# A hybrid decoder layer on eight cores: the rounded high part of each weight chunk comes by a second, converting DMA instead of a cast on an engine

## The chip, the cores and the metric

One Trainium2 chip, eight NeuronCores, one kernel launch. Every core runs the same program and computes 128 of the 1,024 output rows. Times are device microseconds of the slowest core. The cores do not exchange data; each reads its own copy of the inputs from HBM.

## The reference, cut to what matters

The layer is one block of a parallel-branch decoder, in float32:

```python
h = rms_norm(x, norm_in)                       # x: (1024, 1024)
proj = h @ w_in                                # 8,264 columns, cut into qa ka va za qi ki wi qb fb ib gb qc zc gates
oa = dsa_attention(qa, ka, va, qi, ki, wi)     # indexer scores -> causal top-256 -> attention with ALiBi
ob = hgrn2_recurrence(silu(qb), fb, ib, lb)    # gated linear recurrence, 4 heads
mkv = rms_norm(mem, norm_mem) @ w_mem_kv
oc = memory_attention(qc, kc, vc)              # 256 memory tokens
ys = einsum('bsnc,ncd->bsnd', branches, w_branch)
merged = sum over n of sigmoid(gates_n) * ys_n
return x + merged @ w_out
```

Every weight product is taken to nearly float32 precision with float32r operands (a rounded float32 type that TensorE multiplies faster). A weight `w` is split into a high part `w_hi` (w rounded to float32r) and a low part `w_lo = w - w_hi`, the left operand likewise, and three products are summed: hi*hi, hi*lo and lo*hi.

## The kernel before, in words

The weights are cut on the host into 97 chunks of [128 x 1024] float32 (512 KB each), in the order in which TensorE uses them. Two rings in SBUF hold them: `raw` (seven places; the low part `w_lo` lies in the same bytes) and `w_hi` (seven places). A chunk takes the same place number in both. A place becomes free when the last product that reads it is done, that is when semaphore `proj_done` has reached the count of that job plus one (`HI_AFTER[c]`, `RAW_AFTER[c]`). A job is one projection, such as `("qc", 0)`, which reads four chunks, or `("fb", 1)`, which reads one. All chunks of a job come free together.

A chunk passes four stages:

- SP (SyncE) waits for the place and issues the load from HBM (L452, `raw<-in_w`). SP also loads the ten row tiles of x and of the memory tokens (L458), the two gain rows (L462) and the parameters (L473), and issues all of this in one order.
- The high part: DVE for the 47 chunks in the set `HI_DVE` (L854, a copy with conversion), ACT for the other 50 (L615, an activation with the function Copy).
- The low part: DVE for the 56 chunks in `LO_DVE` (L860), Pool for the other 41 (L506).
- TensorE reads both in three products (L1152, L1153, L1154).

The whole program is a written list of steps, `timeline()`, which every engine walks through in the same order: `("rows", a)` normalises and transposes a row tile, `("job", kind, n)` is a projection, and steps such as `("level", l)`, `("kturn", h)` or `("attend", h)` belong to the recurrence and the attention. `SPLIT_AT[c]` is the step at which the splits of chunk c stand in the order of DVE, ACT and Pool: one step behind the job that frees its place, moved by the table `LAG`. TensorE may run projections ahead of their step as filling (`FILL`), but only of chunks whose split step has been passed. DVE puts the 32 rounds of the top-256 search (L901 and L902) between its other work from the step `causal` on, and must have finished them at the step `("qaturn",)`, before the attention.

Each engine works strictly in its own order, so a wait holds everything behind it on that engine. Step 4 is job `("qc", 0)`, step 11 job `("kc", 1)`, step 17 `bounds`, behind job `("vc", 0)`; step 85 is `state`. The split steps of the first seven chunks lie in the steps 0 to 3.

Of the kernel before, what the change touches and what calls it, by code (L numbers as in the profile page):

```python
# [68 lines left out]
HI_DVE = {0, 1, 2, 3, 4, 5, 6, 7, 8, 9, 10, 11, 12, 13, 16, 18, 19, 21, 24, 25, 27, 29, 30, 33, 37, 43, 47, 50, 52,  # L69
          55, 60, 63, 67, 72, 73, 74, 75, 76, 77, 83, 86, 87, 91, 93, 94, 95, 96}  # L70


LAG = {"br": 2, "fb": 2, "ka": 3, ("br", (2, 0)): 4, ("fb", 1): 0, ("gate", (1, 1)): 0, ("ib", (0, 7)): 5,
       ("ka", 1): -6, ("ka", 2): -2, ("ka", 3): -3, ("qa", 0): -2, ("qc", 0): 2, ("vc", 1): -1, ("za", 0): 2}

# [116 lines left out]
def hybrid_layer(nc, x, mem, params_in, gains_in, w, out):  # L192
# [29 lines left out]
    assert SPLIT_AT == sorted(SPLIT_AT)  # L222

# [18 lines left out]
    with ExitStack() as ctx:  # L242
# [174 lines left out]
        def hi_by_dve(c):  # L417

            return c in HI_DVE

# [8 lines left out]
        def high_part(c):  # L429

            mine = sum(hi_by_dve(i) == hi_by_dve(c) for i in range(c + 1))
            return (sem("w_hi_dve" if hi_by_dve(c) else "w_hi_act"), mine)
# [58 lines left out]
        def _(pool):  # L491
# [9 lines left out]
            def lo(c):  # L501
                if lo_by_dve(c):
                    return
                lows[0] += 1
                pool.wait_ge(*high_part(c))
                pool.tensor_tensor(w_lo[:, RAW_AT[c], :], raw[:, RAW_AT[c], :], w_hi[:, HI_AT[c], :].bitcast(F32),  # L506
                                   ALU.subtract).then_inc(sem("w_lo_pool"), 1)

            link(pool.memset(ident[:], 0.0))
# [7 lines left out]
            pool.wait_ge(sem("consts"), 1)  # L517
            link(pool.memset(reset[:], 1.0))
# [61 lines left out]
            for at, step in enumerate(TL):  # L580
                for c in chunks_at(at):
                    lo(c)
# [17 lines left out]
        def _(act):  # L600
# [6 lines left out]

            def hi(c):
                if hi_by_dve(c):
                    return  # L610
                act.wait_ge(*loaded(c))
                if HI_AFTER[c] >= 0:

                    act.wait_ge(sem("proj_done"), HI_AFTER[c] + 1)
                act.activation(w_hi[:, HI_AT[c], :], raw[:, RAW_AT[c], :], ACT.Copy).then_inc(sem("w_hi_act"), 1)  # L615
# [44 lines left out]
            def job(at, kind, n):  # L660
# [10 lines left out]
                elif kind in ("qc", "kc", "qa"):  # L671
# [3 lines left out]
                    for c in chunks_at(at):  # L675
                        hi(c)
# [47 lines left out]
            for at, step in enumerate(TL):  # L724
# [89 lines left out]
                if step[1:2] not in SPLIT_WITHIN:  # L814
                    for c in chunks_at(at):
                        hi(c)


        @block.vector
        def _(dve):  # L820
# [26 lines left out]
            def hi(c):  # L847
                if not hi_by_dve(c):
                    return
                dve.wait_ge(*loaded(c))  # L850
                if HI_AFTER[c] >= 0:

                    dve.wait_ge(sem("proj_done"), HI_AFTER[c] + 1)
                dve.tensor_copy(w_hi[:, HI_AT[c], :], raw[:, RAW_AT[c], :]).then_inc(sem("w_hi_dve"), 1)  # L854

            def lo(c):
                if not lo_by_dve(c):
                    return
                dve.wait_ge(*high_part(c))
                dve.tensor_tensor(w_lo[:, RAW_AT[c], :], raw[:, RAW_AT[c], :], w_hi[:, HI_AT[c], :].bitcast(F32),  # L860
                                  ALU.subtract).then_inc(sem("w_lo_dve"), 1)
# [50 lines left out]
            def head_norm(dst, src, squares, n, chunks=()):  # L912
# [4 lines left out]
                for c in chunks:  # L917
                    hi(c)
                    lo(c)
# [101 lines left out]
            for at, step in enumerate(TL):  # L1021
                if step[0] == "rows":
                    for c in chunks_at(at):
                        hi(c)
                        lo(c)
# [116 lines left out]
                if step[0] != "rows" and step[1:2] not in SPLIT_WITHIN:  # L1142
                    for c in chunks_at(at):
                        hi(c)
                        lo(c)
# [363 lines left out]
```

## Time and profile before

| what | value |
|---|---|
| runs of before, us | 509.08 and 500.01, median 504.55 |
| the profiled execution, us | 499.06 |
| span of its slowest core (core 3), us | 497.3 |
| spans of the eight cores, us | 487.3 to 497.3 |
| TensorE clock granted to core 3, mean | 0.945 of full speed |
| TensorE, DVE, ACT, Pool busy, us | 426.8, 373.1, 215.7, 158.4 |
| data moved by DMA on core 3 | 58.63 MB, 118 GB/s on average |

The profile is that of core 3. The span runs from its first to its last instruction; the profiled execution took 1.8 us more than that. Busy times of TensorE are modelled from pipelined instructions, so that a busy TensorE isn't one at its peak rate. Matmuls (PE) and weight loads (PEld) are separate rows.

### The profile page before, as it was taken

To read this page: it belongs to the slowest core of one execution; us is meant where nothing else is said; L and a number is where in the kernel's file an instruction comes from. 1 tells how busy PE (TensorE), PEld (TensorE's weight loads), DVE (VectorE), ACT (ScalarE), POOL (GpSimd) and SP (SyncE) were. 2 spreads that over 40 slices of the span, in tenths; PEclk is the share of its full clock that TensorE was granted. 3 is DMA by queue.
4 is the path that set the end of the run, shared out by engine and by line. 5 is a ranking of instruction groups with operands and counts; after the bars stand their busy time and mean duration, and the time that the engine had idled before them with its cause. 6 is when DMAs were issued, how large, how long until landed. Compare 5 with 4: busy or idle time off the path is not lost.

```text
span 497.3 us, 6021 instructions; the slowest of 8 cores (487.3 to 497.3 us)
## 1 busy us (share of the span) xinstructions
PE 426.8 (86%) x2348; PEld 366.0 (74%) x2348; DVE 373.1 (75%) x429; ACT 215.7 (43%) x281; POOL 158.4 (32%) x115
## 2 busy tenths in 40 slices
PE   0567985999799979999989999999899799968766
PEld 0455773888688859899978899997587678847554
DVE  1797895626678888999997879998634958685594
ACT  2464643241476757313115532353439157572510
POOL 1331604104210574613217433812111202044450
PEclk9987999898899998999989999999899989997779
DMA  8957628132104132020244144433035115162043
GB/s 177 334 173 250 179 69 242 60 101 111 43 28 183 44 109 104 1 86 0 86 147 146 48 170 169 154 128 100 0 88 209 43 24 231 42 230 109 5 165 127
DMA packets 16300, 58.63 MB, mean 118 GB/s; under 512 B 1936, under 2 KB 1936, under 8 KB 16272
## 3 DMA queue, kind: packets, MB, share of 16 engines
q1 hardware_dynamic: 16272, 58.25, 34.6%
q8 instruction: 19, 0.31, 0.3%
q14 instruction: 9, 0.07, 0.0%
HBM read 57.72 MB, written 0.52 MB: 117 GB/s over the span
## 4 chain that ended last, share of the span: by engine, by line
PE 42%; DVE 30%; DMA 9%; ACT 7%; issue 7%; SPq 2%; POOL 1%; ACTq 0%; DVEq 0%
PE pj L1152 11%; PE pj L1153 10%; PE pj L1154 10%; DMA raw<-in_w 6%; DVE w_hi L854 5%; DVE w_lo L860 4%; DVE score L902 4%; DVE m L901 4%; DMA xt<-in_x 3%; PE px L1276 3%; PE px L1462 2%; SPq L452 1%; DVE bb L976 1%; PE px L1444 1%; ACT w_hi L615 1%
## 5 line engine op out<-in xcount | busy, mean ns | idle before, releaser
L506 POOL TENSOR_TENSOR w_lo<-raw,w_hi 128x1024 fp32r<-128x1024 f32 x41 | 108.8, 2664 | 268.7 <-ACT w_hi L615 158.7
L1152 PE MATMUL pj<-w_hi,h_hi 128*128 128x256 f32 (+1 forms) x360 | 117.5, 326 | 9.2 <-DVE h_lo L843 4.1
L1153 PE MATMUL pj<-w_lo,h_hi 128*128 128x256 f32 (+1 forms) x360 | 114.3, 317 | 0.0
L1154 PE MATMUL pj<-w_hi,h_lo 128*128 128x256 f32 (+1 forms) x360 | 113.9, 316 | 0.0
L860 DVE TENSOR_TENSOR w_lo<-raw,w_hi 128x1024 fp32r<-128x1024 f32 x56 | 92.1, 1652 | 23.1 <-ACT w_hi L615 22.0
L1152 PEld LDWEIGHTS pj<-w_hi,h_hi 128*128 128x128 f32 x360 | 69.6, 193 | 15.8 <-DVE h_lo L843 4.5
L1154 PEld LDWEIGHTS pj<-w_hi,h_lo 128*128 128x128 f32 x360 | 69.4, 193 | 4.5
L1153 PEld LDWEIGHTS pj<-w_lo,h_hi 128*128 128x128 f32 x360 | 69.6, 193 | 3.9 <-issue 0.2
L615 ACT ACTIVATE w_hi<-raw 128x1024 fp32r<-128x1024 f32 x50 | 51.1, 1053 | 31.3 <-DMA raw<-in_w 31.2
L1152 PE MATMUL pj<-h_hi,w_hi 128*128 128x512 f32 x144 | 59.4, 413 | 2.1 <-POOL w_lo L506 2.1
L854 DVE CAST w_hi<-raw 128x1024 fp32r<-128x1024 f32 x47 | 50.1, 1076 | 10.5 <-DMA raw<-in_w 8.3
L1154 PE MATMUL pj<-h_hi,w_lo 128*128 128x512 f32 x144 | 57.0, 396 | 0.0
L1153 PE MATMUL pj<-h_lo,w_hi 128*128 128x512 f32 x144 | 56.9, 395 | 0.0
L901 DVE MAX8 m<-score 128x8 f32<-128x1024 f32 x32 | 39.1, 1221 | 0.5
L902 DVE MATCH_REPLACE8 score<-m,score 128x1024 f32<-128x1024 f32 x32 | 38.7, 1209 | 0.0
L1152 PEld LDWEIGHTS pj<-h_hi,w_hi 128*128 128x128 f32 x144 | 27.7, 193 | 8.8 <-issue 3.2
L1153 PEld LDWEIGHTS pj<-h_lo,w_hi 128*128 128x128 f32 x144 | 27.8, 193 | 6.2 <-issue 0.8
L1154 PEld LDWEIGHTS pj<-h_hi,w_lo 128*128 128x128 f32 x144 | 27.6, 191 | 6.0
L1276 PE MATMUL px<-ident,xt 128*128 128x128 f32 x80 | 13.3, 321 | 18.1 <-DVE xt L835 18.0
L1276 PEld LDWEIGHTS px<-ident,xt 128*128 128x128 f32 x80 | 11.1, 166 | 20.7 <-issue 11.8
L835 DVE SCALAR_TENSOR_TENSOR xt<-xt,ssq,gain_rows 128x1024 f32<-128x1024 f32 x10 | 12.8, 1278 | 10.7 <-DMA gain_rows<-in_gains 10.2
L721 ACT ACTIVATE pr<-pr,amin 128x1024 f32<-128x1024 f32 x8 | 9.2, 1150 | 26.2 <-DVE amin L1017 26.2
(227 smaller groups left out, 694.2 us busy)
## 6 DMA issues: line engine op xcount, KB each, us to landing
raw<-in_w SPq DMA_DIRECT2D x97, 512.0 KB, 5.7
xt<-in_x SPq DMA_DIRECT2D x8, 512.0 KB, 7.4
gain_rows<-in_gains SPq DMA_DIRECT2D x2, 512.0 KB, 10.5
xt<-in_mem SPq DMA_DIRECT2D x2, 512.0 KB, 13.0
xo<-in_x SPq DMA_DIRECT2D x1, 512.0 KB, 4.2
out<-xo SPq DMA_DIRECT2D x2, 256.0 KB, 2.1
params<-in_params SPq DMA_DIRECT2D x1, 42.5 KB, 13.4
```

Of the source, the lines that this page charges most:

```text
L506: pool.tensor_tensor(w_lo[:, RAW_AT[c], :], raw[:, RAW_AT[c], :], w_hi[:, HI_AT[c], :].bitcast(F32), ALU.subtract).then_inc(sem("w_lo_pool ...
L615: act.activation(w_hi[:, HI_AT[c], :], raw[:, RAW_AT[c], :], ACT.Copy).then_inc(sem("w_hi_act"), 1)
L835: dve.scalar_tensor_tensor(out=t[:], in0=t[:], scalar=ssq[:, a:a + 1], in1=gain_rows[gain][:], op0=ALU.mult, op1=ALU.mult).then_inc(sem("h ...
L854: dve.tensor_copy(w_hi[:, HI_AT[c], :], raw[:, RAW_AT[c], :]).then_inc(sem("w_hi_dve"), 1)
L860: dve.tensor_tensor(w_lo[:, RAW_AT[c], :], raw[:, RAW_AT[c], :], w_hi[:, HI_AT[c], :].bitcast(F32), ALU.subtract).then_inc(sem("w_lo_dve"), 1)
L901: link(dve.max(m8[:], score[:]))
L902: link(dve.match_replace(score[:], m8[:], score[:], TAKEN))
L1152: pe.matmul(o, a_hi, b_hi, start=first, stop=False)
L1153: pe.matmul(o, a_hi, b_lo, start=False, stop=False)
L1154: return pe.matmul(o, a_lo, b_hi, start=False, stop=last)
L1276: last = pe.transpose(dst[:, i * P:(i + 1) * P], src[:, i * P:(i + 1) * P], ident[:])
L1462: last = pe.matmul(px[h % 2][:, 0:A_DIM + 1], pt[h % 2][:, i * P:(i + 1) * P], va[:, i, h, :], start=i == 0, stop=i == NT - 1)
```

## The change: what it does

The casts on DVE and ACT are gone, and with them the set `HI_DVE`. Pool issues for every chunk a second DMA from the same bytes in HBM straight into `w_hi`, whose type is float32r, so that the DMA converts. Each place of the `w_hi` ring has a semaphore of its own, which counts 16 for each DMA. The first two of these DMAs are Pool's first instructions, the next five stand behind its constants, and the others stand at step `HIGH_AT[c]`, the step of the job that frees the place (or the split step where that is earlier), ahead of Pool's low parts of that step, behind a wait on `proj_done`. DVE and Pool now wait, ahead of each low part, for both transfers.

```diff
+EARLY = 0
+    HIGH_AT = [min(STEP[HI_AFTER[c]] + EARLY, SPLIT_AT[c]) if c >= RING else -1 for c in range(NCH)]
...
         def high_part(c):
-            mine = sum(hi_by_dve(i) == hi_by_dve(c) for i in range(c + 1))
-            return (sem("w_hi_dve" if hi_by_dve(c) else "w_hi_act"), mine)
+            return (sem(f"w_hi_in{HI_AT[c]}"), 16 * HI_AT[:c + 1].count(HI_AT[c]))
...
     (Pool)
+            def high(c):
+                if HI_AFTER[c] >= 0:
+                    pool.wait_ge(sem("proj_done"), HI_AFTER[c] + 1)
+                pool.dma_start(w_hi[:, HI_AT[c], :], w[c]).then_inc(sem(f"w_hi_in{HI_AT[c]}"), 16)
+            high(0)
+            high(1)
...
+            for c in range(2, RING):
+                high(c)
...
             for at, step in enumerate(TL):
+                for c in range(RING, NCH):
+                    if HIGH_AT[c] == at:
+                        high(c)
                 for c in chunks_at(at):
                     lo(c)
...
     (Pool and DVE, in lo(c))
+                pool.wait_ge(*loaded(c))
                 pool.wait_ge(*high_part(c))
...
     (ACT: hi(c) and its calls are gone)
-                act.wait_ge(*loaded(c))
-                act.activation(w_hi[:, HI_AT[c], :], raw[:, RAW_AT[c], :], ACT.Copy).then_inc(sem("w_hi_act"), 1)
     (DVE: hi(c) and its calls are gone)
-                dve.wait_ge(*loaded(c))
-                dve.tensor_copy(w_hi[:, HI_AT[c], :], raw[:, RAW_AT[c], :]).then_inc(sem("w_hi_dve"), 1)
```

## Rows read from the trace of the kernel before

**Rows 1.** The profile's page: the span in 40 slices, DMA engines busy and GB/s; queue; chain

```profile
DMA  8957628132104132020244144433035115162043
GB/s 177 334 173 250 179 69 242 60 101 111 43 28 183 44 109 104 1 86 0 86 147 146 48 170 169 154 128 100 0 88 209 43 24 231 42 230 109 5 165 127
...
q1 hardware_dynamic: 16272, 58.25, 34.6%
...
PE 42%; DVE 30%; DMA 9%; ACT 7%; issue 7%; SPq 2%; POOL 1%; ACTq 0%; DVEq 0%
```

**Rows 2.** Busy time in stretches of 12.5 us; last columns: clock, DMA share, GB/s

```profile
12.50:25.00 12.50, 7.26 (x25) 5.51 (x23) 8.90 (x8) 5.59 (x12) 4.55 (x2) 1.00 0.99 333
...
75.00:87.50 12.50, 6.28 (x26) 4.22 (x24) 7.32 (x12) 5.23 (x6) 5.73 (x9) 1.00 0.83 246
```

**Rows 3.** The same from 100 to 350 us and of one part: PE, PEld, DVE, ACT, POOL

```profile
100.00:350.00 250.00, 235.88 (x1486) 212.82 (x1484) 210.25 (x249) 106.59 (x136) 91.18 (x58) 0.97 0.27 97
200.00:250.00 50.00, 47.91 (x384) 46.51 (x382) 49.13 (x62) 12.38 (x27) 16.32 (x16) 1.00 0.12 43
```

**Rows 4.** Groups of instructions of the splits: busy us, mean ns, idle before

```profile
L506 POOL TENSOR_TENSOR w_lo<-raw,w_hi 128x1024 fp32r<-128x1024 f32 x41 | 108.8, 2664 | 268.7 <-ACT w_hi L615 158.7
L860 DVE TENSOR_TENSOR w_lo<-raw,w_hi 128x1024 fp32r<-128x1024 f32 x56 | 92.1, 1652 | 23.1 <-ACT w_hi L615 22.0
L615 ACT ACTIVATE w_hi<-raw 128x1024 fp32r<-128x1024 f32 x50 | 51.1, 1053 | 31.3 <-DMA raw<-in_w 31.2
L854 DVE CAST w_hi<-raw 128x1024 fp32r<-128x1024 f32 x47 | 50.1, 1076 | 10.5 <-DMA raw<-in_w 8.3
```

**Rows 5.** Instructions on the tile raw: shortest, median, longest in ns

```profile
L854 DVE CAST w_hi<-raw x47: 677/687/3017, 11.6 to 489.9; 128x1024 fp32r<-128x1024 f32 x47
```

**Rows 6.** DVE's casts alone (L854), in stretches of 50 us

```profile
0.00:50.00 50.00, 10.66 (x11) 0.90 0.78 232
50.00:100.00 50.00, 5.17 (x8) 0.97 0.45 137
...
250.00:300.00 50.00, 9.52 (x5) 0.97 0.35 127
```

**Rows 7.** DMA issues: KB each, median us from issue to landing

```profile
raw<-in_w SPq DMA_DIRECT2D x97, 512.0 KB, 5.7
...
gain_rows<-in_gains SPq DMA_DIRECT2D x2, 512.0 KB, 10.5
```

**Rows 8.** The chain that ended last, in order of time: start, us, what

```profile
27.58 1.21 DVE w_hi L854 x2
...
47.53 2.60 DVE w_hi L854
...
71.66 10.27 DMA raw<-in_w
81.95 1.07 ACT w_hi L615
...
470.05 2.89 DVE w_hi L854
```

**Rows 9.** Timeline of SP, DVE and PE around the chunk loaded at 55.25 us

```profile
55.25 1.75 SPq L452 DMA_DIRECT2D raw<-in_w  x4
61.71 0.68 DVE L854 CAST w_hi<-raw 128x1024 fp32r<-128x1024 f32 x1
62.43 1.22 DVE L860 TENSOR_TENSOR w_lo<-raw,w_hi 128x1024 fp32r<-128x1024 f32 x1
63.71 0.50 PE L1152 MATMUL pj<-w_hi,mem_hi 128*128 128x512 f32 x1 [2.03 <-DVE w_lo L860]
```

**Rows 10.** Timeline of Pool between 248 and 302 us

```profile
262.71 9.93 POOL L506 TENSOR_TENSOR w_lo<-raw,w_hi 128x1024 fp32r<-128x1024 f32 x4 [11.44 <-ACT w_hi L615]
```

**Rows 11.** Timeline around the last chunk: SP, then DVE

```profile
486.49 0.33 SPq L452 DMA_DIRECT2D raw<-in_w  x1
489.85 0.70 DVE L854 CAST w_hi<-raw 128x1024 fp32r<-128x1024 f32 x1 [1.54 <-DMA raw<-in_w]
```

More of the change, by code:

```diff
@@ L67 @@
           96}
-HI_DVE = {0, 1, 2, 3, 4, 5, 6, 7, 8, 9, 10, 11, 12, 13, 16, 18, 19, 21, 24, 25, 27, 29, 30, 33, 37, 43, 47, 50, 52,
-          55, 60, 63, 67, 72, 73, 74, 75, 76, 77, 83, 86, 87, 91, 93, 94, 95, 96}
 LAG = {"br": 2, "fb": 2, "ka": 3, ("br", (2, 0)): 4, ("fb", 1): 0, ("gate", (1, 1)): 0, ("ib", (0, 7)): 5,
        ("ka", 1): -6, ("ka", 2): -2, ("ka", 3): -3, ("qa", 0): -2, ("qc", 0): 2, ("vc", 1): -1, ("za", 0): 2}
+EARLY = 0
 ROWS = [OWN] + [NT + m for m in range(NTM)] + list(range(OWN))
@@ L415, in by_tile @@
             return t[:].rearrange("p (k t) -> p k t", t=P)
-        def hi_by_dve(c):
-            return c in HI_DVE
         def lo_by_dve(c):
@@ L606, in link @@
                 act.wait_ge(sem("act_chain"), chain[0])
-            def hi(c):
-                if hi_by_dve(c):
-                    return
-                act.wait_ge(*loaded(c))
-                if HI_AFTER[c] >= 0:
-                    act.wait_ge(sem("proj_done"), HI_AFTER[c] + 1)
-                act.activation(w_hi[:, HI_AT[c], :], raw[:, RAW_AT[c], :], ACT.Copy).then_inc(sem("w_hi_act"), 1)
             def rsqrt(dst, src, scale=1.0):
@@ L674, in job @@
                     head_squares((sqa[:, 0:WID] if kind == "qa" else sq[:, 0:WID]), ps)
-                    for c in chunks_at(at):
-                        hi(c)
                     head_rms(A_HEADS if kind == "qa" else NH, A_DIM if kind == "qa" else P)
@@ L813, in _ @@
                     act.activation(m_hi[:, 4 * hf:4 * hf + 4, :], heads(px[1][:, HALVES[hf]], 4), ACT.Copy).then_inc(sem("m_hi"), 1)
-                if step[1:2] not in SPLIT_WITHIN:
-                    for c in chunks_at(at):
-                        hi(c)
         @block.vector
@@ L845, in rows_step @@
                     scale(1)
-            def hi(c):
-                if not hi_by_dve(c):
-                    return
-                dve.wait_ge(*loaded(c))
-                if HI_AFTER[c] >= 0:
-                    dve.wait_ge(sem("proj_done"), HI_AFTER[c] + 1)
-                dve.tensor_copy(w_hi[:, HI_AT[c], :], raw[:, RAW_AT[c], :]).then_inc(sem("w_hi_dve"), 1)
             def lo(c):
@@ L858, in lo @@
                     return
+                dve.wait_ge(*loaded(c))
                 dve.wait_ge(*high_part(c))
@@ L917, in head_norm @@
                 for c in chunks:
-                    hi(c)
                     lo(c)
@@ L1023, in _ @@
                     for c in chunks_at(at):
-                        hi(c)
                         lo(c)
@@ L1143, in _ @@
                     for c in chunks_at(at):
-                        hi(c)
                         lo(c)
```

## The prediction

> **What bounds the kernel now.** I read the page's slices first, then the busy times by stretch, then the groups of the splits, then the chain and the timelines. The slices show two different kernels. In the opening, up to about 90 us, the DMA engines carry most of the load, and later they are mostly idle [rows 1]. The finer stretches say how hard: from 12.5 to 25 us the DMA engines are busy 99% of the time at 333 GB/s [rows 2]. All that TensorE needs first comes through that queue, and a transfer issued there takes 10.5 us to land where the median weight chunk takes 5.7 [rows 7]. From 100 to 350 us it is the other way round: TensorE is busy 235.9 of 250 us, DVE 49.1 of 50 in one part, and the DMA engines carry little [rows 3]. So DVE's casts cost something only where DVE holds TensorE up, and TensorE has only 14.1 us of idle time in those 250 us [rows 3]. The chain of waits gives 42% of the span to TensorE, 30% to DVE and 9% to DMA [rows 1].
>
> **What is removed.** 47 casts on DVE, 50.1 us, and 50 on ACT, 51.1 us [rows 4]. Of DVE's 50.1 us some 18 are collisions: the median cast takes 687 ns, the mean 1,076 and the longest 3,017 [rows 4, 5], and 47 x 0.389 us = 18.3. The long ones stand beside Pool's subtractions. The low part on DVE has the same trouble (mean 1,652 ns) and keeps it. With the casts go the waits of the low parts for ACT's casts, 22.0 us on DVE [rows 4].
>
> **What is added.** 97 transfers of 524,288 bytes, 50.9 MB on top of 58.6. Spread over the span that would be 220 GB/s, which the engines can carry, since 333 were seen [rows 2]. It doesn't spread. I go through the stretches.
>
> *The opening, the first seven chunks.* 7 x 0.524 = 3.67 MB are asked for in the first microseconds, in the stretch that is already full. At 333 GB/s that is 11.0 us [rows 2]. Pool's transfers and SP's run on the same engines, so SP's later row tiles and chunks come later by nearly all of it. The row tiles come in a chain (a tile's buffer is loaded again when it has been turned), so the delay isn't caught up. Bounds: 5 us if the stretch after 25 us, where slices of 173 to 250 GB/s leave room [rows 1], takes half of it back; 22 us if a converting transfer moves at half rate. I take 11, since the 99% row is the nearest.
>
> *The opening, the next three batches.* A batch is the three or four chunks whose places one job frees. Its transfers go out within 2 us, and now there are eight. How bare it is, one chunk shows: issued at 55.25, first chunk landed and cast at 61.71, low part at 62.43, and TensorE, which had been idle for 2.03 us, starts at 63.71 [rows 9]. The high part now lands beside the raw part, one more 0.52 MB at 333 GB/s = 1.6 us for the first pair and more for those behind it, less the cast's 0.7 us. The batches issued at about 36, 55 and 71 us are of this kind; the last one is on the chain for 10.27 us until 81.95 [rows 8], and its stretch is 83% full [rows 2]. I take 2 + 2 + 3 = 7 us, bounds 3 and 15.
>
> *What the opening gets back.* DVE has 10.66 + 5.17 us of casts there [rows 6]. On the chain I see 1.21, 2.60 and ACT's 1.07 [rows 8] and the 0.68 ahead of the starved product [rows 9], 5.6 us. I take 5 back, bounds 2 and 9. The opening: 11 + 7 - 5 = 13 us later.
>
> *100 to 350 us.* A place of the ring turns over in 7 x 497 / 97 = 36 us on average, and a landing of 5.7 us [rows 7] that becomes 8 to 12 hides in that. DVE loses its casts, of them 9.52 us between 250 and 300 [rows 6], and the search for the top 256 ends sooner. But TensorE can give back at most its 14.1 idle us, and DVE gets new waits: the low part, which stands one or two steps behind the job that frees the place, now waits for the later of two landings, some 2 to 3 us later than now, in four or five batches, each a wait of the whole of DVE. ACT stood for 31.2 us in all in such waits [rows 4]; that was an engine that could afford it. I take -5 for the casts and +3 for these waits.
>
> *Pool.* It is busy 158 us of 497, so 97 issues fit; no row shows what one costs. Between a fraction of a microsecond, as SP's 0.33 [rows 11], and a subtraction's 2.4 us, I take 1 us. What counts is the order. Pool's low part of a batch holds the next batch's issue, where SP had nothing in front of it. At 262.71 four low parts run back to back for 9.93 us [rows 10]; a batch freed inside such a run is issued up to 10 us late, and its own low parts behind it. I take +3 for this place, bounds 0 and 8. The stretch from 100 to 350: +1 us, bounds -10 and +15.
>
> *350 us to the end.* The attention goes back and forth between TensorE, ACT and DVE, and each loses casts that stand in its way; the one of 2.89 us at 470.05 is on the chain [rows 8]. I take -5. The last chunk is issued at 486.49 and cast at 489.85 [rows 11], with nothing to hide a slower landing: +1.5. One more bare batch near 435 us: +1.5. Together -2, bounds -10 and +12.
>
> **The Trainium skill against this.** A cast takes 687 ns, or up to 3,017 beside Pool [rows 5]. The Trainium skill (SBUF — State Buffer, SBUF: two separate sides) says that a DMA issued from GpSimd has its descriptors written by GpSimd's cores, which are locked out of SBUF while DVE runs a fast copy of float32. By that rule the change removes most of its own enemies, since the casts are such copies; the trace agrees as far as casts and Pool collide, and the transfer itself isn't in it. The Trainium skill (DMA: Bandwidth & Descriptors, Latency and other measured facts) puts the first byte of such a DMA at about 1 us against 0.6; by it each bare landing would be 0.4 us later, an estimate of 2 us over five batches.
>
> **The sum.** 13 + 1 - 2 = +12 us on the profiled execution's 499.1, so 511. The median of the two runs, 504.55, lies 5.5 above that execution; with the same 12 it would be 516.6. Since one run of two was at 500.01, I put the forecast between, at 514.
>
> **Rivals.** (a) *The converting transfer or its issue is dear.* No row shows one. If it moves at half the 333 GB/s, the first seven cost 22 us, each of some ten bare batches 4 us more than I took, and Pool's order makes it worse: +12 + 11 + 40, about 560, less where the ring hides it; from 530 up. It decides from the point where one transfer takes over 3 us of all sixteen engines. For it: nothing but the lack of a row. Against it: the DMA engines have 65% of their time free [rows 1]. (b) *It cancels.* The opening's delay is half taken up by gaps (5 for the first seven, 5 for the batches, less 5 back), and the rest gives -5 to +3: 499 to 507. For it: slices of 69 to 179 GB/s in the opening [rows 1]. (c) *Faster.* DVE is what really holds TensorE: 50 us of casts and 22 us of waits leave it, half of TensorE's 70.5 idle us (497.3 less 426.8 busy) goes with them, 35, and the opening's two additions (11 + 7) are all that stands against it: about -17, 480 to 490. For it: DVE at 49.1 of 50 us between 200 and 250 [rows 3]. Against it: TensorE is at 47.9 there. (d) *It doesn't do what it says*: the transfers queue behind SP's and nothing overlaps; the same sign as (a).
>
> **Chances.** My forecast with its own range of 505 to 528: 0.46. (a) and (d): 0.19. (b): 0.19. (c): 0.16. A measurement of this kernel tells a change of about 2%, 10 us, from none, and my forecast stands near that edge, so of its 0.46 I count 0.28 as slower and 0.18 as within 2%. Faster by over 2%: 0.16; within: 0.37; slower: 0.47. For 8 times in 10 I leave out the far half of (c) and of (a): 493 to 548.
>
> **What would show it.** In the profile after: from 0 to 40 us a DMA share near 0.95, and the row tiles and the first seven chunks landed some 11 us later by 35 us; waits of DVE and Pool for the landing of `w_hi`; DVE's busy time down by 50 to 320 or so, and the idle time of DVE up by more; Pool's busy time up. Right on the mechanism if the stage up to 100 us ends 8 to 18 us later and the span behind it is equal within 8 us. Wrong if the landing of `w_hi` takes over 12 us in the middle of the kernel (then a), or if the rest of the kernel shortens by more than the opening loses (then c).

## The result and the profile after

The changed kernel takes 542.21 us (median of 11 runs, 527.32 to 548.77), the kernel before on the same chips 499.86 (10 runs, 497.45 to 509.08). The ratio is 1.062, with a 95% interval of 1.056 to 1.068: 31 us. The profiled execution took 535.2 us (span of core 5, its slowest: 533.5; the eight cores 508.9 to 533.5), 36.1 more than that of before. In some executions of every kernel TensorE's clock is held near 0.81 of full speed on some neighbouring cores, and the ratios leave out those that it lengthens; five of the kernels below had too few others, so only their traces are used, and where a trace has two such cores (4 and 5 in the one of the changed kernel) the ledger has a second line without them.

The page after: the slices for the granted clock, DMA and GB/s, the two queues, the chain [rows 1].

```profile
PEclk9979586678688888989999999999989999998787
DMA  8998574982820672902109949787406929679292
GB/s 179 344 316 252 210 203 151 310 309 92 315 74 6 205 268 67 321 7 87 73 27 342 323 158 313 259 287 267 157 0 215 336 80 321 232 245 314 80 361 104
...
q1 hardware_dynamic: 16272, 58.25, 32.9%
q0 software_dynamic: 13968, 50.86, 29.2%
...
PE 52%; DMA 27%; DVE 7%; POOL 5%; issue 4%; SPq 3%; ACT 1%; DVEq 0%; POOLq 0%; ACTq 0%
```

On the chain DVE has fallen from 30% to 7% and ACT from 7% to 1%, and DMA has risen from 9% to 27%. The second queue, `q0`, carries the converting transfers. It needs 29.2% for 50.86 MB, the plain queue 32.9% for 58.25 MB: 0.57% per MB for both. By this the conversion isn't slow.

The same stretches as [rows 2, 3], of core 5:

```profile
12.50:25.00 12.50, 2.92 (x6) 1.82 (x6) 2.43 (x3) 2.49 (x5) 2.34 (x1) 1.00 1.07 352
25.00:37.50 12.50, 5.03 (x20) 4.29 (x21) 3.64 (x3) 3.11 (x8) 2.36 (x1) 0.81 1.02 315
75.00:87.50 12.50, 7.57 (x25) 5.87 (x24) 3.42 (x3) 2.35 (x6) 0.00 (x0) 0.64 0.92 268
100.00:350.00 250.00, 234.41 (x1376) 209.48 (x1377) 175.21 (x203) 72.81 (x103) 101.57 (x97) 0.90 0.54 182
```

The full stretch has become two. From 75 to 87.5 us DVE is busy 3.42 us, where it was 7.32: it doesn't work, it waits. TensorE's clock there is 0.64 where it was 1.00. In finer stretches:

```profile
75.00:80.00 5.00, 1.50 (x10) 1.09 (x8) 0.00 (x0) 1.76 (x5) 0.00 (x0) 0.81 1.06 269
80.00:87.50 7.50, 6.07 (x15) 4.77 (x16) 3.42 (x3) 0.60 (x1) 0.00 (x0) 0.53 0.82 268
```

After the wait, from 80 us on, it is at nearly the lower of its two levels (1.2 of 2.4 GHz, 0.50). The 0.81 ahead of that is another thing, and cores 4 and 5 alone have it; it comes up at the end. (The 0.81 from 25 to 37.5 us is only a mean of the two levels.)

The groups of the splits, with the waits ahead of them [rows 4], and the landings [rows 7]:

```profile
L505 POOL TENSOR_TENSOR w_lo<-raw,w_hi 128x1024 fp32r<-128x1024 f32 x41 | 102.2, 2500 | 134.1 <-DMA w_hi<-in_w 92.4
L849 DVE TENSOR_TENSOR w_lo<-raw,w_hi 128x1024 fp32r<-128x1024 f32 x56 | 75.0, 1358 | 96.5 <-DMA w_hi<-in_w 71.4
L512 POOL DMA_DIRECT2D w_hi<-in_w x97 | 53.4, 559 | 135.4 <-PE pj L1140 133.9
...
w_hi<-in_w POOLq DMA_DIRECT2D x97, 512.0 KB, 8.6
raw<-in_w SPq DMA_DIRECT2D x97, 512.0 KB, 7.6
...
xt<-in_mem SPq DMA_DIRECT2D x2, 512.0 KB, 22.7
```

DVE's casts (50.1 us) are gone and its low part fell from 1,652 to 1,358 ns, but 71.4 us of waits for the landing of `w_hi` stand in their place. A landing grew from 5.7 to 7.6 us for the raw part, and the new one takes 8.6; the two tiles of the memory tokens land after 22.7 us, before after 13.0. Issuing costs Pool 0.56 us each.

**A ledger of jobs.** For each projection I took from the trace the end of its last product, and the mean over the eight cores. The first line is of before in us, the others are differences to it. The last column is the latest core's end of the last job. A line "6 cores" leaves out the two cores whose clock was held at 0.81 from about 47 to 207 us (e12: 39 to 198): 4 and 5 in after and e11, 2 and 3 in e9, 6 and 7 in e10 and e12.

| kernel | qc(0) | qi(0) | zc(0) | qa(0) | ka(0) | ka(1) | gate(1,1) | gate(0,1) | wo(0) | wo(1) | latest core |
|---|---|---|---|---|---|---|---|---|---|---|---|
| before | 29.3 | 79.9 | 104.3 | 250.4 | 340.3 | 358.3 | 401.8 | 440.1 | 481.6 | 489.4 | 494.1 |
| after | +11.8 | +19.8 | +21.0 | +17.3 | +22.0 | +28.8 | +25.0 | +28.8 | +24.0 | +28.7 | +36.2 |
| after, 6 cores | +11.8 | +19.2 | +20.2 | +14.1 | +19.0 | +25.9 | +22.4 | +26.2 | +22.0 | +26.4 | +29.2 |
| e1 | -0.1 | -0.8 | -0.5 | -4.9 | -0.1 | +6.3 | +2.4 | +5.3 | +0.3 | +5.5 | +8.9 |
| e2 | +11.5 | +17.7 | +19.3 | +19.7 | +19.9 | +20.3 | +20.5 | +20.4 | +20.7 | +20.5 | +24.4 |
| e3 | +6.9 | +19.7 | +20.4 | +20.6 | +31.9 | +36.6 | +36.7 | +43.4 | +43.8 | +46.0 | +52.1 |
| e4 | +11.5 | +20.0 | +21.3 | +7.7 | +27.6 | +32.6 | +28.0 | +32.7 | +27.5 | +31.6 | +39.2 |
| e5 | -0.5 | -5.6 | -7.1 | -15.3 | -17.4 | -14.1 | -17.7 | -18.4 | -11.5 | -11.6 | -10.6 |
| e6 | +11.4 | +25.7 | +22.8 | +21.2 | +23.6 | +32.4 | +31.3 | +41.1 | +39.1 | +45.2 | +46.2 |
| e7 | 0.0 | +8.8 | +9.6 | +6.3 | +12.4 | +19.4 | +15.7 | +19.7 | +15.6 | +21.2 | +28.2 |
| e8 | -0.1 | -1.2 | -0.5 | -5.0 | -4.2 | -4.5 | -4.4 | -4.1 | -4.1 | -4.1 | -3.3 |
| e9 | +11.2 | +18.1 | +18.5 | +14.1 | +19.0 | +25.1 | +20.4 | +24.0 | +17.9 | +23.1 | +39.5 |
| e9, 6 cores | +11.5 | +17.8 | +17.9 | +10.9 | +15.7 | +22.1 | +17.3 | +20.6 | +14.4 | +19.6 | +25.1 |
| e10 | +11.1 | +19.9 | +20.7 | +17.8 | +23.1 | +25.6 | +21.8 | +25.1 | +20.1 | +24.5 | +38.5 |
| e10, 6 cores | +11.3 | +19.4 | +18.9 | +13.7 | +18.6 | +21.2 | +17.0 | +20.0 | +15.4 | +19.9 | +25.6 |
| e11 | +11.2 | +19.2 | +20.8 | +18.9 | +23.2 | +30.0 | +26.4 | +29.5 | +24.8 | +25.7 | +32.4 |
| e11, 6 cores | +11.5 | +19.3 | +20.5 | +17.0 | +21.2 | +28.0 | +24.3 | +27.3 | +22.7 | +23.1 | +30.2 |
| e12, 6 cores | -0.2 | -0.9 | -0.4 | -3.0 | -1.3 | -4.4 | -4.0 | -3.7 | -2.3 | -2.4 | -1.7 |
| e13 | -0.6 | +6.2 | +7.3 | +6.3 | +6.6 | +6.7 | +6.8 | +7.1 | +8.0 | +7.9 | +11.0 |
| e14 | 0.0 | -1.5 | -1.0 | -3.4 | +1.9 | +4.5 | +0.1 | +3.1 | -2.3 | -1.3 | +6.5 |
| e15 | -0.5 | -0.8 | -0.5 | -2.0 | -0.8 | -0.7 | -4.2 | -4.6 | -3.0 | -3.1 | +1.6 |
| e16 | -0.5 | -1.5 | -0.8 | -1.3 | 0.0 | -3.1 | -6.3 | -6.6 | -5.7 | -5.9 | -1.7 |
| e17 | -0.6 | -1.6 | -1.7 | -1.2 | -0.8 | -4.2 | -4.0 | -3.9 | -3.0 | -3.2 | -3.1 |
| e18 | 0.0 | -1.2 | -0.8 | -4.0 | -2.4 | -5.1 | -8.0 | -7.4 | -8.2 | -6.9 | -2.6 |

Each line is one execution, so steps between jobs say more than a difference of 1 or 2 us does. Read along the line "after": 11.8 us are lost before the first job, 9.2 more by zc(0), 1.0 from there to ka(0), 6.7 behind it, and the latest core ends 7.5 us further behind the mean than before. Together 36.2. Without cores 4 and 5 the steps are 11.8, 8.4, -1.2, 7.4 and 2.8, together 29.2, which is nearer to the 31 us of the ratio. The clock costs cores 4 and 5 some 10 us (last section); without it core 7 would have been the latest, so by this estimate 7.0 of the 36.2 us are not the change's.

Where the step to zc(0) comes from, the chain of core 5 shows [rows 8, 9]:

```profile
44.64 12.70 DMA raw<-in_w
...
57.36 1.24 DVE w_lo L849
...
58.64 0.80 PE pj L1138
...
69.97 10.09 DMA w_hi<-in_w
...
80.15 1.24 DVE w_lo L849
...
93.21 14.04 DMA w_hi<-in_w
...
107.33 1.25 DVE w_lo L849
108.58 0.24 issue
108.82 1.25 DVE w_lo L849
110.07 1.15 DVE h_lo L840
111.22 0.14 issue
111.36 0.72 PE px L1346 x4
```

Three batches in turn hold the chain for 12.70, 10.09 and 14.04 us. Not all of that is new. On the chain of before the first batch stood for 10.22 us and the third for 10.27 [rows 8]:

```profile
37.28 10.22 DMA raw<-in_w
```

The second took 8.4 us there from its issue to the end of its first low part [rows 9], where it takes 11.4 now. So from core 3 of before to core 5 of after the three grew by 2.5, 3.0 and 3.8 us, the second of them with its cast already gone. In the last one DVE's `h_lo`, the left operand of row tile 9, has nothing to do with those chunks, but it stands behind their low parts. The same happens later, at the end of the search, and at the last chunk, here as DVE's own timeline [rows 11]:

```profile
363.59 9.10 DMA w_hi<-in_w
372.87 1.08 issue
373.95 0.68 DVE merged L945
374.63 1.15 DVE m L890
```

```profile
524.47 1.22 DVE L849 TENSOR_TENSOR w_lo<-raw,w_hi 128x1024 fp32r<-128x1024 f32 x1 [2.67 <-DMA w_hi<-in_w]
```

The last chunk's transfer was issued at 517.16, so it takes 7.3 us to the low part. In before it was 3.4 us to the cast (489.85 less 486.49) [rows 11] and 4.1 to the low part:

```profile
490.58 1.23 DVE L860 TENSOR_TENSOR w_lo<-raw,w_hi 128x1024 fp32r<-128x1024 f32 x1
```

### The profile page after: what moved, and what is told of

The parts are those of the page before. It is cut to its first block, busy times and chain, and to the rows that moved or that the text cites. A ratio compares the mean times of both kernels' runs of the same rounds, so it can differ in the third digit from the quotient of the medians.

```text
span 533.5 us, 6025 instructions; the slowest of 8 cores (508.9 to 533.5 us)
## 1 busy us (share of the span) xinstructions
PE 444.1 (83%) x2348; PEld 379.1 (71%) x2348; DVE 322.1 (60%) x382; ACT 168.3 (32%) x231; POOL 199.0 (37%) x212
## 3 DMA queue, kind: packets, MB, share of 16 engines
q1 hardware_dynamic: 16272, 58.25, 32.9%
q0 software_dynamic: 13968, 50.86, 29.2%
## 4 chain that ended last, share of the span: by engine, by line
PE 52%; DMA 27%; DVE 7%; POOL 5%; issue 4%; SPq 3%; ACT 1%; DVEq 0%; POOLq 0%; ACTq 0%
DMA w_hi<-in_w 20%; PE pj L1138 14%; PE pj L1139 13%; PE pj L1140 13%; DMA raw<-in_w 7%; POOL w_lo L505 3%; PE px L1262 2%; DVE w_lo L849 2%; PE px L1448 2%; POOL w_hi L512 1%; SPq L450 1%; PE px L1300 1%; SPq L456 1%; PE px L1430 1%; PE px L1285 1%
## 5 line engine op out<-in xcount | busy, mean ns | idle before, releaser
L505 POOL TENSOR_TENSOR w_lo<-raw,w_hi 128x1024 fp32r<-128x1024 f32 x41 | 102.2, 2500 | 134.1 <-DMA w_hi<-in_w 92.4
L1138 PE MATMUL pj<-w_hi,h_hi 128*128 128x256 f32 (+1 forms) x360 | 120.0, 333 | 25.4 <-POOL w_lo L505 8.1
L849 DVE TENSOR_TENSOR w_lo<-raw,w_hi 128x1024 fp32r<-128x1024 f32 x56 | 75.0, 1358 | 96.5 <-DMA w_hi<-in_w 71.4
L1140 PE MATMUL pj<-w_hi,h_lo 128*128 128x256 f32 (+1 forms) x360 | 116.6, 324 | 0.0
L512 POOL DMA_DIRECT2D w_hi<-in_w x97 | 53.4, 559 | 135.4 <-PE pj L1140 133.9
L1138 PE MATMUL pj<-h_hi,w_hi 128*128 128x512 f32 x144 | 62.6, 435 | 1.0 <-POOL w_lo L505 1.0
L1140 PE MATMUL pj<-h_hi,w_lo 128*128 128x512 f32 x144 | 60.4, 419 | 0.0
L1139 PE MATMUL pj<-h_lo,w_hi 128*128 128x512 f32 x144 | 60.3, 419 | 0.0
L890 DVE MAX8 m<-score 128x8 f32<-128x1024 f32 x32 | 39.1, 1222 | 0.5
L1262 PE MATMUL px<-ident,xt 128*128 128x128 f32 x80 | 14.1, 340 | 21.5 <-DVE xt L832 21.5
L1262 PEld LDWEIGHTS px<-ident,xt 128*128 128x128 f32 x80 | 12.0, 175 | 23.8 <-DVE xt L832 12.7
L1138 PE MATMUL pj<-w_hi,mem_hi 128*128 128x512 f32 x32 | 16.0, 501 | 13.8 <-DVE w_lo L849 13.8
L1138 PEld LDWEIGHTS pj<-w_hi,mem_hi 128*128 128x128 f32 x32 | 7.7, 241 | 16.2 <-DVE w_lo L849 14.3
## 6 DMA issues: line engine op xcount, KB each, us to landing
xt<-in_x SPq DMA_DIRECT2D x8, 512.0 KB, 11.2
xt<-in_mem SPq DMA_DIRECT2D x2, 512.0 KB, 22.7
```

Of the source, the lines that this page charges most:

```text
L512: pool.dma_start(w_hi[:, HI_AT[c], :], w[c]).then_inc(sem(f"w_hi_in{HI_AT[c]}"), 16)
L890: link(dve.max(m8[:], score[:]))
L1138: pe.matmul(o, a_hi, b_hi, start=first, stop=False)
L1139: pe.matmul(o, a_hi, b_lo, start=False, stop=False)
L1140: return pe.matmul(o, a_lo, b_hi, start=False, stop=last)
L1262: last = pe.transpose(dst[:, i * P:(i + 1) * P], src[:, i * P:(i + 1) * P], ident[:])
```

## The experiments

Most of them restore the casts for some chunks. The set `BY_DMA` holds the chunks with the converting transfer; all others are cast on the engine that did it before:

```diff
+BY_DMA = set(range(23, 97))
...
             def high(c):
+                if c not in BY_DMA:
+                    return
...
+                    hi(c)
                     lo(c)
```

**e1 and e2, the change cut in two.** e1 has `BY_DMA = set(range(23, 97))`, e2 `set(range(23))`.

> The first 23 chunks get their high part by the casts of before (DVE or ACT, same sets), chunks 23 to 96 by the converting DMA. Theory O (most of the loss is the opening, where the doubled bytes meet full DMA engines: the changed kernel's job qi ends 27 us later on its slowest core and 12 to 25 us later on the others): about 24 of the 31 us come back, ratio to before 1.005 to 1.02. Rival L (every bare landing in the whole kernel costs a few us, some 20 batches): only the opening's share of the batches comes back, ratio 1.035 to 1.05.

> The complement: chunks 0 to 22 by the converting DMA, 23 to 96 by the casts of before. Theory O: the loss stands nearly whole, ratio 1.04 to 1.06, and with the run that casts the first 23 it adds up to about 1.062. Rival L: 1.015 to 1.03. If DVE's and ACT's relief behind the opening was worth much, this kernel is slower than the changed one, above 1.065.

e1: 512.38 us, ratio 1.024 (1.018 to 1.031). e2: 523.76, 1.051 (1.046 to 1.057). e1 lies between its two forecasts. The two losses add up to 1.075, more than the 1.062 of both together, so the parts don't simply add. The first 23 chunks carry most of the loss, and e2's ledger gets nothing back behind them: +19.3 at zc(0), +20.5 at the end. But the other 74 cost too. Up to qa(0) they gain 4.9 us, then lose it, and lose 6.4 at ka(1) and 5.2 at the last job.

**e3, the bytes without the relief.** Before, with a plain second load of each chunk that SP issues into the place of `w_hi`; the cast waits for it and overwrites it.

```diff
+                sp.dma_start(w_hi_plain[:, HI_AT[c], :], w[c]).then_inc(sem(f"w_hi_in{HI_AT[c]}"), 16)
...
+                act.wait_ge(sem(f"w_hi_in{HI_AT[c]}"), 16 * HI_AT[:c + 1].count(HI_AT[c]))
```

> The kernel before with all its casts, and behind each load of a raw chunk a second plain load of the same 512 KB by SP into the place of the high part, which the cast waits for and then overwrites. No DMA from Pool, no conversion. If the bytes make the loss (doubled traffic with its longer landings), it is as slow as the changed kernel or slower, since the casts stand behind the landing too: ratio 1.06 to 1.09. If Pool's order or Pool's way of issuing makes it: 1.02 or less. Chunks' landings: 7 to 9 us median by the first, 6 by the second.

551.65 us, 1.107 (1.100 to 1.114). That is above its forecast. Plain bytes do the damage as well as converted ones: +20.4 at zc(0) against +21.0, though by another way, with less lost at the first job (+6.9) and more behind it. The casts are kept here and wait for both landings. Behind zc(0) the kernel is not a pure test, since SP's own order now holds loads (SPq is 10% of its chain, against 3%).

**e4, Pool without low parts.** After with `LO_DVE = set(range(97))`.

> The changed kernel with all 97 low parts on DVE, so that Pool's order holds only the converting DMAs and its own small work and a DMA is issued as soon as its place is free. Theory of Pool's order (low parts hold the next batch's issue): 5 to 12 us faster than the changed kernel, ratio to before 1.035 to 1.05. Rival (bytes and landings alone): DVE takes 41 x 1.2 = 50 us more and waits for every landing, so equal or slower, 1.06 to 1.09.

541.78 us (median of 5, 528.76 to 549.38), no ratio. Pool now waits for nothing but its places. The opening stays (+21.3 at zc(0)), so Pool's order is not its cause. At qa(0) the ledger stands at +7.7 for +17.3, and by ka(0) at +27.6: what Pool's share of the low parts costs between is real (its order, or its 2.50 us for a low part where DVE takes 1.36; the run doesn't part the two), but DVE with 41 more low parts loses it again during the search. In time it settles nothing.

**e5, the relief without the bytes.** The first seven chunks are cast; from chunk 7 on there is neither cast nor second load, and the products read what is in `w_hi`. A low part waits for the raw landing alone. It leaves out the high parts of 90 chunks.

```diff
             if c in BY_DMA:
+                return loaded(c)
...
             def high(c):
+                return
```

> What the relief of DVE and ACT is worth with no price: the first seven chunks are cast as before, and from chunk 7 on the high part is neither cast nor loaded (the products read what the first seven left in the ring, so the high parts of 90 chunks are left out of the computation; the low parts are still subtracted). No added bytes, no DMA from Pool. My prediction took 5 us back in the opening, 5 between 100 and 350 us and 5 behind: 485, ratio 0.97. Rival c of the prediction (DVE really holds TensorE): 0.95 to 0.96. Rival (TensorE and the row tiles hold everything): 0.985 or above.

486.68 us, 0.974 (0.965 to 0.983), as forecast. That is all that the casts can give: 13 us, of the 101 that they keep the engines busy. Of these 7.1 are there at zc(0). From -18.4 at gate(0,1) the ledger falls back to -11.5 at wo(0); the cause of that stays open.

**e6, conversion from SBUF.** After, with the converting transfer reading `raw` behind its landing. The first seven move too: Pool issues them at their split steps, no longer ahead of its constants.

```diff
-                pool.dma_start(w_hi[:, HI_AT[c], :], w[c]).then_inc(sem(f"w_hi_in{HI_AT[c]}"), 16)
+                pool.wait_ge(*loaded(c))
+                pool.dma_start(w_hi[:, HI_AT[c], :], raw[:, RAW_AT[c], :]).then_inc(sem(f"w_hi_in{HI_AT[c]}"), 16)
```

> The changed kernel with the converting DMA reading the raw chunk in SBUF instead of HBM, behind its landing. HBM bytes are as before the change (58 MB), the DMA engines still carry all 109 MB, and each high part comes one landing later. If HBM's rate is the limit in the opening: the first seven cost less and the job qi ends under 12 us later than before. If the DMA engines are the limit, or the landing's length: as slow as the changed kernel or slower, ratio 1.06 to 1.12. I expect the latter, 1.08, since 333 GB/s with engines 99% busy looks like the engines.

548.7 us, 1.099 (1.091 to 1.108). The landings:

```profile
raw<-in_w SPq DMA_DIRECT2D x97, 512.0 KB, 5.7
w_hi<-raw POOLq DMA_DIRECT2D x97, 512.0 KB, 4.7
```

The raw part lands as fast as before, so the growth from 5.7 to 7.6 us comes from the two transfers running side by side; whether they meet in HBM or in the DMA engines this doesn't say, since here they also run one after the other. A converting transfer from SBUF takes 4.7 us, no more than a plain one from HBM. It is slower all the same, because the two landings follow one another.

**e7, the first seven cast.** `BY_DMA = set(range(7, 97))`.

> The changed kernel with the casts of before for chunks 0 to 6 alone. If the first seven's 3.67 MB are worth their transfer time (11 us; the changed kernel's first job ends 11.8 us later than before on the mean of the cores): 11 to 12 us come back, ratio 1.035 to 1.04, and the job qi ends about 8 us later than before. Rival (the delay of the first seven would have been absorbed by the three bare batches behind it): 4 to 6 us, 1.05.

527.18 us (median of 4, 517.31 to 531.98), no ratio. The first job is back to 0.0, and at zc(0) 9.6 us are still lost. So the first seven chunks are worth 11.8 us, and nearly as much again comes from elsewhere.

**e13, the bare batches alone.** `BY_DMA = set(range(7, 23))`, 16 chunks in four batches; the fourth, 19 to 22, is first read by zc(0).

> The kernel before with the converting transfer for chunks 7 to 22 alone; the first seven are cast as before. Theory (the bare batches cost by themselves, since each pair of landings takes 10 to 14 us and DVE stands behind it): the first job as before, qi(0) +7 to +9 us, ratio 1.015 to 1.025. Rival (the 8 us are the first seven's delay grown on its way, and the batches alone cost the forecast's net 2): qi(0) +1 to +3 us, ratio 1.00 to 1.006.

509.46 us, 1.020 (1.013 to 1.027). The ratio is the theory's. The ledger has +6.2 at qi(0), a little under it, +7.3 at zc(0) and +7.9 at the end. The chain of its core 7 shows why:

```profile
34.44 10.58 DMA raw<-in_w
...
56.88 9.58 DMA w_hi<-in_w
...
77.56 13.15 DMA w_hi<-in_w
```

With chunks 7 to 22 alone in the second queue the landings are nearly as long as in the changed kernel. Without cast and transfer (e5) zc(0) ended 7.1 us early, with the transfer 7.3 late. So the pairs of the four batches cost 14.4 us gross; those of the first three, at qi(0), 11.8 (5.6 early, 6.2 late).

**e9, the order behind the late landing.** After, the low parts of chunks 15 to 18 behind row tile 9: `LAG[("vc", 1)]` from -1 to 2.

> The changed kernel with one entry of LAG moved: the low parts of chunks 15 to 18 stand three steps later, behind the left operand's low part of row tile 9. Theory (the opening loses more than the bytes because DVE waits in order for the late pair of landings and holds unrelated work behind it): job kc(1) to zc(0) end 3 to 6 us earlier than in the changed kernel's ledger (+21.0 at zc(0) becomes +15 to +18), the ratio goes from 1.062 to 1.05 to 1.056. Rival (the bytes alone set the opening, whatever stands behind): zc(0) stays within 1.5 us of +21.0, or comes later, since the low parts that TensorE needs next are later too.

No ratio (538.9 us, median of 5, its before at 504.23). At zc(0) +18.5 for +21.0, on six cores +17.9 for +20.2. The direction is that of the theory, but e10 and e11, which leave the opening alone, stand at +18.9 and +20.5 there. So the stray work behind the landing is worth 1 to 2.6 us and isn't clear of the spread; most of the step is the landing itself.

**e10, the end of the search.** After, with one entry added:

```diff
-       ("ka", 1): -6, ..., ("vc", 1): -1, ("za", 0): 2}
+       ("ka", 1): -6, ..., ("vc", 1): -1, ("za", 0): 2, ("va", (1, 7)): 3}
```

> The changed kernel with one entry added to LAG: the low parts of chunks 64 and 65 stand three steps later on DVE, behind the last rounds of the search. Theory (the last rounds of the search wait behind the landing of chunks 64 and 65, which is worth the step from +22.0 to +28.8 us between the jobs ka(0) and ka(1)): that step falls to under 3 us, the last job from +28.7 to +22 to +25, ratio 1.045 to 1.053. Rival (TensorE needs chunks 64 and 65 itself at that time, so that it waits for them in place of the search): the step stays within 2 us of 6.8.

No ratio (537.93 us, median of 6). The step between ka(0) and ka(1) is 2.5 us, it was 6.8. But chunks 64 and 65 weren't the only ones. In its chain on core 6 the next pair has taken their place, then a low part, then the last rounds:

```profile
354.01 12.20 DMA w_hi<-in_w
...
366.29 1.23 DVE w_lo L849
367.52 1.15 DVE m L890
```

**e11, the tail.** After with `BY_DMA = set(range(92))`.

> The changed kernel with the five last chunks (92 to 96) cast by DVE as before, and no second transfer for them. Theory (the last chunk is bare and its pair of landings costs 7.3 us from issue to low part where 3.4 us stood before): from the job gate(0,1) to the last job the ledger, which goes from +28.8 to +28.7 on the mean core and by up to +4.7 on the slowest, gives back 3 to 4 us on the last job; ratio 1.054 to 1.057. Rival (TensorE ends late for what is lost earlier, and the tail waits for the output's own work): under 1 us.

535.86 us, 1.072 (1.057 to 1.086; its 6 runs are no better than after's, and too scattered to show 4 us). In the ledger the step from wo(0) to wo(1) falls from 4.7 to 0.9 us (six cores: 4.4 to 0.4): the last chunks' transfers cost some 3.8. The time doesn't show it.

**e14, all three places mended.** `BY_DMA = set(range(23, 92))` and the entry of e10.

> The changed kernel with the three named places mended: chunks 0 to 22 and 92 to 96 cast as before, the splits of chunks 64 and 65 behind the end of the search. Theory (these places are the whole loss): the run with the first 23 cast had +5.5 us in the last job's ledger; less some 4 at the end of the search and 4 at the tail it stands at -4 to 0, ratio 0.995 to 1.005. Rival (other waits take their place, such as the batch near 435 us or Pool's order): +3 us or more, ratio above 1.01.

509.76 us, 1.012 (1.004 to 1.019). The mean core is where the theory put it, -1.3, but the latest core is at +6.5, and the ratio follows the latest core. Its chain (core 1) holds one more pair ahead of the search:

```profile
323.67 13.58 DMA w_hi<-in_w
337.35 1.23 DVE w_lo L880
338.58 1.15 DVE m L921
```

The named places are most of the loss, 5 of 6 percent, of which e10's entry would have given before 0.6 too (e17 below). What stays is the step at ka(1) on most cores and that cores drift apart.

**e8, e12, e15, e16: where the transfer helps.** e8 has `set(range(23, 44))`; e12 adds the entry of e10; e15 has `set(range(23, 44)) | set(range(70, 77))`; e16 adds the entry to that.

> The converting DMA for chunks 23 to 43 alone, casts elsewhere. In the run that cast the first 23, the mean of the cores was 5 us ahead of the kernel before at the job za, and lost it from chunk 45 on. If that lead is DVE's and ACT's relief in a stretch with room in the DMA engines and keeps to the end: 3 to 5 us faster than before, ratio 0.99 to 0.995. Rival (TensorE waits later for something else, such as the end of the search): 1.00.

> The kernel before with the converting transfer for chunks 23 to 43 alone, and the splits of chunks 64 and 65 three steps later. Theory (the transfer is worth having only where DVE is the bound and places come free long ahead, 5 us there; the splits of chunks 64 and 65, now two casts and low parts, stand ahead of the search's last rounds): 0.985 to 0.995 of the kernel before, a version faster than both. Rival (the 5 us at the jobs of the middle are swallowed by the attention behind it and moving the splits only moves the wait): 0.997 to 1.005, as with the transfer in the middle alone.

> The kernel before with the converting transfer for chunks 23 to 43 and 70 to 76. Theory (in every kernel whose casts are gone the ledger falls by some 4.7 us between ka(2) and gate(1,1), and it doesn't where the casts stay, so the casts of chunks 70 to 76 stand on the path): the ledger falls by 4 us there on top of the 4 to 5 of the middle, ratio 0.985 to 0.993. Rival (that fall only gives back what the end of the search had lost): no fall, ratio 0.995 to 1.003.

> The same with the splits of chunks 64 and 65 behind the end of the search. Theory (two casts and two low parts stand ahead of the last rounds of the search in the kernel before too): the job ka(1) ends 1 to 3 us earlier than in the run with the two stretches alone, ratio 0.98 to 0.99. Rival (TensorE needs these chunks then): no difference.

| kernel | median us | ratio (95%) |
|---|---|---|
| e8 | 498.53 | 1.000 (0.996 to 1.005) |
| e12 | 505.0 (before 504.23) | none |
| e15 | 497.21 | 0.996 (0.992 to 1.000) |
| e16 | 491.67 | 0.989 (0.984 to 0.995) |

e16 is faster than both kernels, by 1.1%, a small change that its interval still keeps from none. e15's time is what its rival said. From ka(1) to gate(1,1) e15 gains 3.5 us and e16 3.2, like the changed kernel (3.8) and e1 (3.9), where e2, e3, e8 and e13, which keep those casts, gain nothing. The casts of chunks 70 to 76 stand on the path. e8's 4 us in the ledger didn't show in its time, so I don't call them shown. e12 has no ratio; its six cores stand at -2.4 at the last job, no better than the entry alone (e17, -3.2), so the transfer of chunks 23 to 43 brings nothing to the end there either.

**e17 and e18: how much of it is the transfer.** e17 is before with the entry of e10 and nothing else. e18 is e16 with chunks 85 to 91 too.

> The kernel before with the splits of chunks 64 and 65 three steps later and nothing else. Theory (the 1.1% gained by the version in two stretches is half this and half the transfer): ratio 0.993 to 0.998, the ledger -2 us from ka(1) on. Rival (without the transfer these chunks' casts then stand between the search's end and TensorE): 1.000 or more.

> The version in two stretches with the late split, and the transfer for chunks 85 to 91 too. Theory (casts of 85 to 91 stand on the path between gate(0,1) and wo(0)): the ledger falls by 3 to 5 us there, ratio 0.981 to 0.986. Rival (the fall of the changed kernel only gives back what it lost at gate(0,1)): flat there, ratio 0.987 to 0.993.

e17: 495.72 us, 0.994 (0.990 to 0.998). e18: 494.21 us, 0.989 (0.982 to 0.995). By the medians of the ratios half of e16's gain is the order, which the kernel before could have had alone (the intervals overlap): its own step at ka(1) is -3.4. So e10's 4.3 us were mostly not the transfer's. With the order mended on both sides, ka(0) to ka(1) costs 2.6 us in e14 against -3.4 in e17, 6.0 us more: the transfers of chunks 44 to 69 hold the search however chunks 64 and 65 are placed. From gate(0,1) to wo(0) e18 gains 0.8, e17 loses 0.9. The extra stretch is worth nothing in time, as its rival said.

## Why the prediction was wrong

The sign was right, the size wasn't: +31 by the ratio and +36 on the profiled execution against +12 (the forecast of 514 holds 15). The prediction's own test of its mechanism failed on both counts. It wanted the stage up to 100 us to end 8 to 18 us later, and zc(0) ends 21.0 later (20.2 on six cores). It wanted the rest equal within 8 us, and the rest adds 15 (9.0). By its own steps:

| step | forecast | measured on the mean core | on six cores |
|---|---|---|---|
| the first seven chunks | +11 | +11.8 (qc(0)); e7 takes it to 0.0 | +11.8 |
| the next batches, less what the opening gets back | +7 - 5 = +2 | +9.2 (zc(0) less qc(0)); e13 alone +7.3 | +8.4 |
| 100 to 350 us | +1 | +1.0 (zc(0) to ka(0)) | -1.2 |
| 350 us to the end | -2 | +6.7 | +7.4 |
| the latest core against the mean | not in the sum | +7.5 | +2.8 |

**The step that failed first** is "2 + 2 + 3 = 7" for the three batches. I had priced the pair as the landing of one chunk plus its bytes, 1.6 us for the first pair [rows 2, 9]. On the chain the waits for a batch were 10.1 to 14.0 us, where two of them had been 10.2 and 10.3, since eight transfers share the engines and DVE needs the late one of each pair. The three grew by 9.3 us on the two cores shown; gross, against a kernel with neither cast nor transfer, they cost 11.8 us (e13 and e5 at qi(0)), and 14.4 with the fourth batch, which the sum left out. That is 5 to 7 us over the 7. The bytes alone would have been a price from above: three batches of four more chunks are 12 x 0.524 = 6.3 MB, 19 us at 333 GB/s [rows 2], in a stretch that was 45% full already [rows 6].

**What the opening gets back** was sized well, 5 against 7.1 in e5, but that is where nothing is late. In the changed kernel DVE stands idle for 9 of the 12.5 us from 75 us on, and a cast less on an engine that waits for a landing is worth nothing there; how much of the 7.1 is lost that way no run measures by itself.

**350 us to the end** has three terms of the wrong size. The search's last rounds stand behind low parts that wait for a pair; I had priced such waits at +3 for DVE in an earlier stretch, and here they cost 6.8 on one job, 6.0 of it the transfer's (e14 against e17). The last chunk cost 3.8, not 1.5 (e11). The batch near 435 us stands in a step of 3.8 (gate(1,1) to gate(0,1)), not 1.5; that it is this batch is read from the place alone. The casts of chunks 70 to 76 gave back 3.8 of the 5 that I had taken; the 4.8 between gate(0,1) and wo(0) mostly undo what was lost just before, since e18 with those transfers gains only 1.7 more there than e17 without. Then the last job loses 4.7 again.

**The latest core.** I added means to the span of the slowest core. The time is the latest of eight, and this change spreads them; the forecast has no term for that. The 7.5 us of the profiled execution are not its size, since the two cores at 0.81 are in them; the other six spread 2.8 us more than before. In three more executions of the changed kernel, without such cores, the longest span is 8.3, 11.2 and 11.9 us above the mean of the eight, in before's trace 4.7. So it is 3 to 7 us.

**The middle and Pool.** DVE's busy time fell to 322.1 us, as foretold, and the ledger moves by 1.0 where +1 was forecast; that is a sum of gains and losses of some 5 us each (e1: -4.9 at qa(0), back to -0.1 at ka(0)), so it is right only as a sum; without cores 4 and 5 it is -1.2. An issue costs Pool 0.56 us, where I took 1. The landing of `w_hi` in the median was 8.6 us, under the 12 that I had named as the sign of rival (a).

**The rivals.** (a) falls by its mechanism: 0.57% of the engines per MB, converted or not, and 4.7 us from SBUF (e6). Its range, from 530 up, holds the median and the profiled execution, which mine doesn't, but for another reason. (b) and (c) fall. (c)'s "half of TensorE's idle time" was 35 us; with all casts gone and no transfer, e5 gains 13.

**The Trainium skill.** With the casts gone Pool's low part fell by 164 ns and DVE's by 294. The Trainium skill (SBUF — State Buffer, SBUF: two separate sides) has DVE and GpSimd take turns at a shared port, so that a cast less would be a wait less for Pool; the trace agrees in sign, but the loads changed too and no run isolates it. The Trainium skill (DMA: Bandwidth & Descriptors, Latency and other measured facts) has the first byte of a GpSimd DMA 0.4 us later. Here the landing of `w_hi` takes 1.0 us more than the raw one, 8.6 against 7.6 us; beside the growth of both it doesn't decide, and e3, where SP issues both, loses as much up to zc(0).

## What to carry to other kernels

Where places come free just before they are needed, bound the price of a second load from above by the whole batch's bytes at the full rate: 11.0 us against 11.8 where the queue was full, 19 against 11.8 where it was half full. Count every instruction that stands behind the wait on its engine. An operation taken off an engine gives back time only where its input wasn't late. Look for the stretches one at a time: the same change was worth -3 us for chunks 70 to 76, +8 for chunks 7 to 22 and +12 for the first seven, and the version that uses it in the good places alone, with the order mended, is 1.1% faster than before, about half of it by the order alone. Before a latest core goes into a sum, read the clock of each core: here two cores at 0.81 made 7 us that were not the change's.

## What the runs showed of the hardware

**Neighbouring cores fall apart.** The cores of e1:

```profile
core 0: 490.0 us, clock 0.958
core 1: 505.8 us, clock 0.943
core 2: 506.2 us, clock 0.936
core 3: 492.9 us, clock 0.952
core 4: 491.3 us, clock 0.948
core 5: 504.5 us, clock 0.942
core 6: 489.2 us, clock 0.955
core 7: 505.5 us, clock 0.939
```

In each pair (0,1), (2,3), (4,5), (6,7) one core is 13 to 16 us later, now the even one, now the odd one. Over the runs the gap within a pair is on average 12.7 us in the changed kernel (8.3 at least) and 5.1 in the kernel before (1.3 at least, 17 runs). The Trainium skill (HBM Reference, Specifications (TRN2)) says that the two cores of a pair share one HBM's bandwidth, about 358 GB/s each when both stream. In the changed kernel core 5 moved 352 GB/s from 12.5 to 25 us. A partner that is a little ahead would then get its batch first, and the other wait; that part is argued, and no run with one core idle was made.

**Two cores held at 0.81 of the clock.** The 150 to 200 us of the cores 4, 5 and 7 in the changed kernel's trace:

```profile
150.00:200.00 50.00, 50.00 (x197) 41.61 (x196) 38.35 (x47) 27.41 (x25) 15.32 (x13) 0.81 0.41 139
```

```profile
150.00:200.00 50.00, 50.00 (x201) 41.84 (x200) 32.89 (x40) 28.18 (x26) 10.57 (x10) 0.81 0.44 147
```

```profile
150.00:200.00 50.00, 48.33 (x221) 39.73 (x219) 42.27 (x51) 30.49 (x28) 16.00 (x14) 1.00 0.45 156
```

TensorE of cores 4 and 5 is busy for all of the 50 us and still has 0.81 of the full clock, which is neither of its two levels; core 7 has 1.00. This holds from 48 to 208 us on both cores, apart from stretches at the lower level, and on no other. From zc(0) to gb(0) cores 4 and 5 take 81.5 and 81.7 us, the other six 70.6 to 73.0, and the eight cores of before 73.6 to 75.3. The traces of e9, e10, e11 and e12 have such a pair too, one of the pairs (2,3), (6,7) and (4,5); the other traces have none. Executions of before show it in their means: cores 0 and 1 at 0.906 and 0.887 in one of those beside e17, where the other six have 0.944 to 0.964. So it isn't the change's doing; what brings it on, no run shows.

**The clock falls where TensorE waits.** On core 3, which has no such stretch, TensorE is busy 31.4 of the 50 us from 50 to 100 us at a clock of 0.82; in before 40.7 us at 0.97. From 100 to 150 us it is 0.84 against 0.93. Between zc(0) and gb(0) this costs nothing on balance, since the six cores are faster there than before.
